# Attention's distance bias moved into 128-row score products, with queries streamed per block and one group of sums in rotating banks

## The diff under test

Distance becomes part of the score product. Keys get 64 more rows per component, of which four are not zero; queries get 64 more rows per block with a version for keys to the left (0) and one for keys to the right (1). The product of the extra rows is the whole bias, so exp needs no bias operand, a block has one group of sums, and the tables, fpm and `bias_tables` go. KT doubles in size, so queries no longer fit: they go to DRAM (q_s) through three buffers Qst and come back per block into QB. The sums and the transposes share four banks in rotation. Eb has four buffers instead of three.

```diff
 # queries of a block (new): load_q is issued by SyncE, bias_q by VectorE
+            def load_q(e, n):
+                h, r = blocks[n]
+                for c in range(2):
+                    for v in range(2):
+                        e.dma_start(out=QB[n % 2][data_rows[c], c, v, :], in_=q_s[h, r, data_rows[c], :]).then_inc(s_qld[n % 2], 16)
+            def bias_q(e, n):
+                h, r = blocks[n]
+                for c in range(2):
+                    for v in range(2):
+                        e.tensor_scalar(out=QB[n % 2][bias_rows[c], c, v, :], in0=QBase[bias_rows[c], v, :], scalar1=dq[bias_rows[c], v, r:r + 1], scalar2=None, op0=ALU.add).then_inc(s_qb, 1)
...
 # a_sync
+                    def store_q(sp, oi):
+                        e.wait_ge(*evicted(sp * 12 + oi))
+                        e.dma_start(out=q_s[oi, sp, :, :], in_=Qst[(4 * sp + oi) % 3][:]).then_inc(s_qst[(4 * sp + oi) % 3], 16)
                     for t in range(3, NT):
                         load_x(t)
+                        if t >= 9 and t % 4 == 1:
+                            for oi in range(3):
+                                store_q((t - 9) // 4, oi)
+                        if t >= 10 and t % 4 == 2:
+                            store_q((t - 10) // 4, 3)
+                    for sp in (NSP - 2, NSP - 1):
+                        for oi in range(4):
+                            store_q(sp, oi)
+                        if sp == NSP - 2:
+                            load_q(e, 0)
+                            load_q(e, 1)
...
 # a_vector, ahead of scaled(0), behind 13 small instructions
+                    for kt in range(NT):
+                        e.tensor_scalar(out=KB[:, kt * 128:(kt + 1) * 128], in0=lof[:], scalar1=ecol[:, 1:2], scalar2=ka[:, kt:kt + 1], op0=ALU.mult, op1=ALU.add).then_inc(s_tab, 1)
...
+                    for h in range(NH):
+                        for c in range(2):
+                            e.tensor_scalar(out=KT[bias_rows[c], h, c, :], in0=KB[bias_rows[c], :], scalar1=8.0 * SLOPES[h], scalar2=None, op0=ALU.mult).then_inc(s_kb, 1)
...
+                    bias_q(e, 0)
+                    bias_q(e, 1)
...
 # evictions in a_vector; a_scalar's are alike
-                                        dst = QT[:, oi % 4, cols] if oi < 4 else KT[:, oi % 4, cols] if oi < 8 else mixT[:, 4 + oi % 4, cols]
-                                        e.tensor_copy(out=dst, in_=src).then_inc(s_evD, 1)
+                                        if oi < 4:
+                                            m = 4 * (sp - 1) + oi
+                                            if m >= 3:
+                                                e.wait_ge(s_qst[m % 3], 16 * (m // 3))
+                                            e.tensor_copy(out=Qst[m % 3][:], in_=src).then_inc(s_evD, 1)
+                                        elif oi < 8:
+                                            e.tensor_copy(out=KT[0:64, oi - 4, 0, cols], in_=src[0:64, :])
+                                            e.tensor_copy(out=KT[64:128, oi - 4, 1, cols], in_=src[64:128, :]).then_inc(s_evD, 1)
...
 # qk in b_tensor, for each component c; steps with a > 3 are like a < 0, with version 1
-                            ins = e.matmul(ps[:, c * 512:(c + 1) * 512], lhsT=KT[c * 64:(c + 1) * 64, h, kt * 128:(kt + 1) * 128], rhs=QT[c * 64:(c + 1) * 64, h, r * 512:(r + 1) * 512], start=True, stop=not inr)
+                            lhs = KT[:, h, c, kt * 128:(kt + 1) * 128]
+                            if a < 0:
+                                ins = e.matmul(ps[:, c * 512:(c + 1) * 512], lhsT=lhs, rhs=QB[n % 2][:, c, 0, :], start=True, stop=True)
...
+                            else:
+                                m = (a + 1) * 128
+                                e.matmul(ps[:, c * 512:c * 512 + m], lhsT=lhs, rhs=QB[n % 2][:, c, 1, 0:m], start=True, stop=False)
+                                if a < 3:
+                                    e.matmul(ps[:, c * 512 + m:(c + 1) * 512], lhsT=lhs, rhs=QB[n % 2][:, c, 0, m:512], start=False, stop=False)
+                                ins = e.matmul(ps[:, c * 512 + m - 128:c * 512 + m], lhsT=ident[:], rhs=Cd[:, h, :], start=False, stop=True)
...
 # b_scalar; the lambda loads and lams now stand at the start of attention, ahead of the first exp
-                        e.activation(out=Eb[:, si % 3, :, :].rearrange("p c n -> p (c n)"), in_=ps[:, 0:1024], func=AF.Exp, bias=colb[:, h, a + 28:a + 29], scale=0.125).then_inc(s_exp, 1)
-                        if kt == 22 and n >= 1:
-                            rstd(n - 1)
+                        e.activation(out=Eb[:, si % NE, :, :].rearrange("p c n -> p (c n)"), in_=ps[:, 0:1024], func=AF.Exp, scale=0.125).then_inc(s_exp, 1)
...
 # sums of block n, group g; the transposes of the block before use group 3, at step 20
+                def bank(n, g):
+                    b0 = (3 * n + g) % 4 * 512
+                    return pq[:, b0:b0 + 512]
...
 # b_pool
+                    for n in range(NBK):
+                        e.wait_ge(s_var, n + 1)
+                        e.tensor_tensor(out=ssb[:], in0=ssb[:], in1=mhalf[:], op=ALU.pow).then_inc(s_rstd, 1)
```

More of the change, by code:

```diff
@@ L226, in a_vector @@
                     e.tensor_single_scalar(out=ident[:], in_=iota_i[:], scalar=0, op=ALU.is_equal).then_inc(s_ident, 1)
+                    e.wait_ge(s_iota0, 2)
+                    e.tensor_single_scalar(out=hi_i[:, 44:45], in_=hi_i[:, 44:45], scalar=63, op=ALU.bitwise_and).then_inc(s_tab, 1)
+                    e.tensor_copy(out=lof[:], in_=lo_i[:]).then_inc(s_tab, 1)
+                    e.wait_ge(s_tab, 2)
+                    for i in range(4):
+                        e.tensor_single_scalar(out=ecol[:, i:i + 1], in_=hi_i[:, 44:45], scalar=i, op=ALU.is_equal).then_inc(s_tab, 1)
@@ L227, in a_vector @@
+                    e.tensor_scalar(out=lof[:], in0=iota_i[:], scalar1=0.0, scalar2=None, op0=ALU.max).then_inc(s_tab, 1)
+                    e.wait_ge(s_tab, 13 + NT + 6)
+                    for h in range(NH):
+                        e.tensor_scalar(out=Cd[:, h, :], in0=lof[:], scalar1=-16.0 * SLOPES[h], scalar2=None, op0=ALU.mult).then_inc(s_tab, 1)
+                    bias_q(e, 0)
+                    bias_q(e, 1)
                     e.wait_ge(s_gm, 16)
@@ L489, in b_vector @@
+                        e.tensor_copy(out=mixT[:, h, r * 512:(r + 1) * 512], in_=bank(m + 1, 3).bitcast(BF16)[:, 0:512]).then_inc(s_mix, 1)
+                    for n in range(NBK):
+                        if n >= 1:
                             combine(n - 1)
-                        elif n >= 1 and kt == 26:
+                            if n + 1 < NBK:
+                                e.wait_ge(s_qk, NT * n)
+                                bias_q(e, n + 1)
                             normalize(n - 1)
-                    combine(len(blocks) - 1)
@@ L493, in b_vector @@
-                    normalize(len(blocks) - 1)
+                        for g in range(3):
+                            w_ = 387 if g < 2 else 258
+                            if g < 2:
+                                e.wait_ge(s_avb, 2 * n + g + 1)
+                            else:
+                                e.wait_ge(s_av, NT * (n + 1))
+                            e.tensor_copy(out=Oul[:, 3 * g:3 * g + w_ // 129, :].rearrange("p i v -> p (i v)"), in_=bank(n, g)[:, 0:w_]).then_inc(s_oev, 1)
@@ L884, in transposed @@
                         e.wait_ge(s_halo, 2 * b + 2)
[L885 removed]
+                    e.activation(out=dst, in_=pt.rearrange("p (k m) -> p k m", k=KC)[:, :, 0:n], func=AF.Copy).then_inc(s_h2T, 1)
                 def final_rstd(g):
```

381 lines of the change are left out of this document (171 added, 210 removed).

## What the kernel has to compute

```python
z = h @ w_in                                   # queries, keys, values, Fourier input
s = einsum('qd,kd->qk', q, k) / 8 - slope[h] * abs(pos_q - pos_k)
p = softmax(s)                                 # for each head and component c = 0, 1
a = p[c=0] - lam * p[c=1]                      # differential attention
o = rmsnorm(a @ v) ; o_ft = real(fft2(u)) @ w_ft
x = x + concat(o, o_ft) @ w_out
x = x + (silu(conv(gate)) * conv(val)) @ w_down   # gated MLP, width 2816
```

## Baseline

| | us |
|---|---|
| median of three runs | 2936.78 |
| lowest and highest | 2923.5 and 2965.99 |
| span of the profiled execution, slowest core | 2923.3 |
| spans of the eight cores | 2902.4 to 2923.3 |
| TensorE busy in the span | 2550.5 |
| ScalarE busy | 1902.3 |
| VectorE busy | 1419.6 |

### Profiler output for the unedited kernel

One profiled execution on the slowest core, in us unless ns is written; L12 is line 12 of the kernel. 1 busy time (PEld: TensorE's weight loads), 2 busy tenths in 40 slices (PEclk: granted clock), 3 DMA queues, 4 the chain that ended last, 5 costly groups with the idle time before them and its releaser, 6 DMA issues. The chain is left out here.

```text
span 2923.3 us, 60371 instructions; the slowest of 8 cores (2902.4 to 2923.3 us)
## 1 busy us (share of the span) xinstructions
PE 2550.5 (87%) x20584; PEld 1524.3 (52%) x20584; DVE 1419.6 (49%) x3481; ACT 1902.3 (65%) x2749; POOL 307.4 (11%) x428
## 2 busy tenths in 40 slices
PE   5997999899899998998675389898989898989897
PEld 2443555455555554555443165555656464737464
DVE  2444133333342334333466175666657584838484
ACT  3342999899899998998646264655555463727373
POOL 1110000000000000000100021221212030303031
PEclk9998999999999999999855699999999999989999
DMA  9991000000000000000156322323333232414241
GB/s 166 145 139 9 2 2 2 2 2 2 2 2 2 2 2 1 2 2 2 30 132 153 123 96 93 110 93 110 102 101 109 94 124 80 138 58 131 73 131 51
DMA packets 128005, 191.11 MB, mean 65 GB/s; under 512 B 74711, under 2 KB 87639, under 8 KB 126686
## 3 DMA queue, kind: packets, MB, share of 16 engines
q1 hardware_dynamic: 74494, 163.65, 18.1%
q0 software_dynamic: 53216, 23.60, 7.2%
HBM read 183.55 MB, written 36.70 MB: 75 GB/s over the span
## 5 line engine op out<-in xcount | busy, mean ns | idle before, releaser
L356 PE MATMUL pc<-VA,Eb 128*128 128x129 bf16 x8192 | 667.2, 223 | 39.4 <-DVE Oul L485 31.8
L356 PEld LDWEIGHTS pc<-VA,Eb 128*128 128x128 bf16 x8192 | 483.3, 98 | 295.5 <-issue 258.8
L399 ACT ACTIVATE Eb<-pb,colb 128x1024 bf16<-128x1024 f32 x512 | 586.7, 1146 | 65.7 <-PE pb L343 40.2
L399 ACT ACTIVATE Eb<-pa,colb 128x1024 bf16<-128x1024 f32 x512 | 587.6, 1148 | 27.1 <-PE pa L343 25.1
L843 PE MATMUL pa<-h2T,wup 128*128 128x258 bf16 x2816 | 367.5, 279 | 20.4 <-ACT h2T L885 13.7
L795 POOL TENSOR_TENSOR aT<-tgv 128x256 bf16<-128x256 f32 x352 | 257.0, 730 | 983.3 <-ACT tgv L900 592.1
L843 PE MATMUL pb<-h2T,wup 128*128 128x258 bf16 x2816 | 358.5, 274 | 0.9 <-DVE tgv L967 0.9
L852 PE MATMUL pc<-Wdn,aT 128*128 128x512 bf16 x1408 | 310.8, 380 | 21.5 <-POOL aT L795 17.1
L843 PEld LDWEIGHTS pa<-h2T,wup 128*128 128x128 bf16 x2816 | 256.8, 99 | 118.9 <-issue 84.5
L843 PEld LDWEIGHTS pb<-h2T,wup 128*128 128x128 bf16 x2816 | 254.1, 97 | 94.3 <-issue 62.8
L919 ACT ACTIVATE tgv<-pa,wcv 128x256 f32<-128x256 f32 x352 | 197.8, 564 | 117.4 <-PE pa L843 101.0
(11 more groups left out here) (154 smaller groups left out, 2239.5 us busy)
## 6 DMA issues: line engine op xcount, KB each, us to landing
wup<-wup_s SPq DMA_DIRECT2D x176, 512.0 KB, 3.4
xt<-x SPq DMA_DIRECT2D x32, 512.0 KB, 8.4
x<-x SPq DMA_DIRECT2D x32, 512.0 KB, 3.7
y<-x SPq DMA_DIRECT2D x32, 512.0 KB, 2.6
wup_s<-w_up POOLq DMA_DIRECT2D x16, 704.0 KB, 16.9
y_s<-Yb SPq DMA_DIRECT2D x64, 128.0 KB, 1.7
Y<-y_s SPq DMA_DIRECT2D x16, 512.0 KB, 12.8
Wdn<-w_down POOLq DMA_DIRECT2D x22, 256.0 KB, 17.5
```

Source lines behind the costliest of these rows:

```text
L356: ins = e.matmul(acc_ap(idx), lhsT=Eb[:, si % 3, c, j * 128:(j + 1) * 128], rhs=VA[:, kt, h, :], start=(opens and idx % 3 == 0), stop=(clo ...
L399: e.activation(out=Eb[:, si % 3, :, :].rearrange("p c n -> p (c n)"), in_=ps[:, 0:1024], func=AF.Exp, bias=colb[:, h, a + 28:a + 29], scal ...
```

## Forecast, written ahead of the run

ScalarE's exps were taken to pace attention's calm steps, TensorE the projections. Attention -123, ahead of the first exp -11, start +5, query stores +42 sum to -87: 2836.5, raised to 2843 us; own range 2805 to 2880, with rivals 2790 to 2897.

## On the chip

The kernel now needs 3.5% less time.

The changed kernel takes 2825.46 us (four runs, 2823.89 to 2830.07); the ratio to the kernel before is 0.9646, 95% interval 0.9624 to 0.9667. Its profiled span is 2824.3, 99.0 under that of before.

What follows compares the result with a forecast made beforehand.

Steps and rivals of the forecast that it cites:

- The loop: Attention: with two score buffers, exp, restart, two score products and hand-over take 1.955 us per two steps, 0.975 a step.
- TensorE becomes the bound: Rival, chance 0.11: gaps around the score products stay, an attention step takes 1.10 us, total 2971.
- the exp is no shorter: Rival, chance 0.15: exp stays at 1.11 us without its operand, 1.01 a step, 38 us more, total 2881.
- The price of the operand: ScalarE's exp in attention: each per-partition pointer costs 0.08 us, so dropping the bias takes its pace from 1.00 to 0.92.
- The gaps: TensorE in attention: idle 0.115 and 0.10 us where 64-row and 128-row products meet, both taken as gone.
- The diagonal and the block change: Attention: an extra 128-column product at 128 diagonal steps adds 8 us; 31 block changes of 0.37 add 11.
- The store stall: Projections: TensorE waits 5.5 us for query stores, plus 1.5 at low clock, in six groups: +42 us.
- stores land early: Rival, chance 0.18: query stores do not stand behind the x load, land in 1.7 us, the 42 vanish, total 2801.
- stores land late: Rival, chance 0.08: query stores take 16.6 us each and key rows fill slowly, 88 + 13 instead of 47, total 2897.
- The start: Start of projections: VectorE's position rows delay the first product from 27.17 to 32.5 us, +5; ends 0 and +13.
- a landing of about 2: Ahead of the first exp: lambda loads land in about 2 us, about 5 of 16.2 stay, saving 11.
- The last addition: Whole kernel: most runs lie above the profiled execution, so half the distance to the median raises 2836.5 to 2843 us.

Runs made afterwards that it cites:

- The ninth product: Changed kernel with the first of a step's eight value products issued twice; 2837.2 to 2844.7 us, ratio 0.9705 to the kernel before.
- 64-row runs: Changed kernel with score products on the 64 data rows: everywhere, 2835.2 and 2837.9 us; only off the diagonal, 2785.5 to 2787.6 us.
- fixed banks: Changed kernel with the sums always in the same three banks and the transposes in the fourth; 2831.0 to 2837.3 us, ratio 0.9654.

## Looking back

### Why the prediction was right, and where it was not

**The loop held, its size was off by 2%.** Forecast 0.975 a step out of 1.04, 0.14, 0.605 and 0.17; measured 1.02, 0.15, 0.59 and 0.15, which is 0.955, and 0.962 as the mean of the calm steps. The mis-sized terms are the exp (taken from the bare Square of 1.048; it takes 1.02), the products and the hand-over to ScalarE. Over 1024 steps that is most of the 15 us by which attention came out shorter. Three runs show that the loop sets the pace, and not TensorE's work. The ninth product leaves the calm steps as they are; the operand put back lengthens them by half of what it adds to the exp; and the shorter products on 64 rows take them down to ScalarE's own pace. "TensorE becomes the bound" fails, and so does "the exp is no shorter". One of the signs named came only by half: each second exp starts 0.92 behind the one before it, at ScalarE's pace, so the loop binds by some 0.04 a step.

**The price of the operand was right, in part by luck.** The two rows behind the 0.08 differ in more than the pointers: one reads PSUM, the other SBUF, and their functions differ. The two runs that change the operand alone give 0.09 (1.11 and 1.02).

**The gaps were right.** Value products follow 0.43 behind the score products, and the 64-row runs bring the gaps back. The Trainium skill (TensorEngine Tiling (Array Packing), Key Properties) says that TensorE is drained at a change of tiling mode; the 0.08 to 0.11 per change agrees. The Trainium skill (TensorE: Matmul & The Clock Gate, Part 3) advises to run products of fewer than 128 rows side by side. Giving that up off the diagonal cost 35.5 us here, and the change still gains: dropping the operand alone gave 65, and of the other differences the diagonal steps gave 127 x 0.51 = 65, the fourth steps 28 x 0.81 = 23, the 24th 28 x 0.41 = 12.

**Half of the diagonal's gain is not the tables'.** The prediction read 1.32 off two diagonal steps and took it for all: 41 us lost before. The mean was 1.55, which is 127 x 0.55 = 70, because the fourth diagonal step took 2.17 (now 1.08) and the other three 1.34 (now 1.03). There a group of sums had just closed, and TensorE's value products waited for VectorE to copy it out, as in this line of the kernel before:

```profile
336.32 1.07 PE L356 MATMUL pc<-VA,Eb 128*128 128x129 bf16 x8 [2.14 <-DVE Oul L485]
```

So of the 65 some 32 x 1.09 = 35 stand where a group of sums closed, and 95 x 0.31 = 30, net of the longer score products, at the other three steps with their shorter table products. The forecast, built up from the new kernel's steps, did not use the 41.

**The diagonal and the block change held.** Forecast 8 and 11; measured 127 x (1.04 - 0.96) = 10 and 31 x (0.27 + 0.14) = 13, where the copies were taken at 0.15 and the transposes at 0.22. With fixed banks the copies cost 0.34 more, against 0.3 by the same reckoning.

**The store stall held, as a mean**: six waits of 4.5 on average instead of 5.5. The first store of each of the six groups, issued 0.4 behind an x load, landed in 6.6, 12.6, 5.9, 9.5, 9.3 and 4.1, mean 8.0 instead of 8.9; less 3.4, the room that the prediction reckoned, these are the six waits to within 0.15. The x loads ahead landed in 6.6, 12.2, 5.0, 8.6, 9.1 and 4.2, so a store does land just behind its x load; "stores land early" and "stores land late" fail. The order in one ring of the Trainium skill (DMA: Bandwidth & Descriptors, Queues, rings and completion order) agrees. What spreads them goes with GpSimd's copies of `w_up`, which the prediction's sum does not name: the last two are issued from 206 to 209, and x loads from 224 on land in 3.3 to 4.2, those before in 4.8 to 13.3; no run leaves the copies out. The 24 products behind the first five waits take 6.62 to 7.44 instead of 5.34, which is 8.9 of the 37.4 - 27.2 = 10 us left (taken: 1.5 per wait); behind the short last wait they take 5.34.

**The start held in its sum, not in its terms**: 32.20 against 32.5, with the eight fillings at 9.99 where I took 12 and the 32 small instructions at 8.7 instead of 6.7 (32 of 0.21); that the two cancel is luck. By the four elements a cycle of the Trainium skill (VectorE: DVE Perf Modes, Mode 4x_2P) the prediction had an estimate of about 10 for the eight; the trace agrees.

**The step that failed is "a landing of about 2" for the lambda loads.** I took an idle store's 1.7 and set aside the 16.6 of these very loads as due to their queue. With nothing ahead of them at the start of attention, the four took 12.1 from the first issue to the first use, where issues and landing were taken at about 4, and 9 of the 11 us forecast there did not come. ScalarE's table load of 1.28 had no term either. The run with lambda's exp at step 24 gave the 12 us back.

**The last addition was wrong too**: half the distance from the profiled run to the median, 6.5. The changed kernel's four runs lie within 6.2 us, and its profiled one in their midst. With attention 15 too long, the stall 5 too long, the rest 1.5 and the lambda loads 9 the other way, the sum missed by 12: the lambda loads hid part of the other misses, which is luck. With the 6.5, 2843 stood against 2825.46.

### What to carry to other kernels

When two engines pass buffers back and forth, write down the loop (work of one, hand-over, work of the other, hand-over, divided by the buffers) and compare it with each engine's own time: here it was above both, and a busy share of 99% said otherwise. Where a new transfer shares a queue with a large load, look at its place among the waits of that queue before adding buffers: one position was worth 37 us with the buffers unchanged. A small transfer is priced by a transfer of its own kind, and its consumer belongs where its result is needed.

### What I had not expected of the hardware

Small loads with many short rows land late even where nothing stands ahead of them. All transfers from 318 to 332 us, packets by size, and two kinds of them (KB each, median us to landing):

```profile
DMA packets 3095, 0.16 MB, mean 11 GB/s; under 512 B 3094, under 2 KB 3094, under 8 KB 3094
...
lamt<-lambda_q SPq DMA_DIRECT2D x2, 32.0 KB, 7.3
lamt<-lambda_k SPq DMA_DIRECT2D x2, 32.0 KB, 9.4
```

32 KB took 7 to 9 us. What stands behind them is not what slows them at the start: up to 322.5, before the loads of `w_conv` were issued (322.72), the queue moved 92 packets at 9 GB/s and kept the DMA engines busy for 2.1% of the time. From 300 to 318 us, at the end of the projections, 128 KB of queries took less than a quarter of that:

```profile
q_s<-Qst SPq DMA_DIRECT2D x3, 128.0 KB, 1.7
```

Whether the size of the packets or the reading of the same 256 bytes by all partitions makes it slow was not tried.
